# Low parts of the FFN weights of an eight-core encoder trunk: thirty moved from GpSimd to VectorE, one the other way

**Profile.** How to read it: one execution, slowest core, us unless ns; L and a number is a source line. 1 busy time by engine, 2 the same in 40 slices (tenths; PEclk the granted TensorE clock), 3 DMA queues, 4 the chain that set the end, 5 groups by cost and what they waited for, 6 DMA issues and landing times.

```text
span 733.3 us, 10787 instructions; the slowest of 8 cores (723.1 to 733.3 us)
## 1 busy us (share of the span) xinstructions
PE 699.8 (95%) x3426; PEld 560.7 (76%) x3426; DVE 467.3 (64%) x565; ACT 347.9 (47%) x499; POOL 202.0 (28%) x125
## 2 busy tenths in 40 slices
PE   7999999999999999999969999999999869999995
PEld 5687878787787778787747988899966657788884
DVE  3531466654520567657874698588665678988883
ACT  4641455446242655435614455363434682766650
POOL 0055510000254400001123225232034292544420
PEclk9999999999999999999969999999999988888887
DMA  8950399624431422246446688877509479899940
GB/s 254 271 180 29 116 144 163 162 86 145 144 130 43 143 62 84 85 145 218 147 156 201 204 269 257 268 229 224 181 5 249 150 207 305 252 320 337 322 151 29
DMA packets 35733, 129.52 MB, mean 177 GB/s; under 512 B 4080, under 2 KB 4288, under 8 KB 35680
## 3 DMA queue, kind: packets, MB, share of 16 engines
q1 hardware_dynamic: 32256, 116.73, 49.3%
q0 software_dynamic: 3008, 11.62, 9.3%
q10 hardware_dynamic: 416, 0.50, 0.3%
HBM read 124.50 MB, written 4.33 MB: 176 GB/s over the span
## 4 chain that ended last, share of the span: by engine, by line
PE 85%; DVE 6%; ACT 3%; issue 3%; DMA 2%; DVEq 0%; ACTq 0%; SPq 0%
PE bank L570 16%; PE bank L571 16%; PE bank L572 16%; PE bank L1362 8%; PE bank L1465 5%; PE bank L1467 4%; PE bank L1466 4%; PE bank L1363 4%; DVE WL L541 3%; PE bank L647 2%; PE bank L787 2%; ACT WH L532 2%; PE bank L759 2%; DMA raw<-in_x 1%; PE bank L791 1%
## 5 line engine op out<-in xcount | busy, mean ns | idle before, releaser
L541 DVE TENSOR_TENSOR WL<-raw,WH 128x1024 fp32r<-128x1024 f32 x125 | 201.5, 1646 | 74.6 <-ACT WH L532 74.4
L532 ACT ACTIVATE WH<-raw 128x1024 fp32r<-128x1024 f32 x157 | 156.2, 1050 | 28.3 <-DMA raw<-in_weights 24.7
L551 POOL TENSOR_TENSOR WL<-raw,WH 128x1024 fp32r<-128x1024 f32 x32 | 83.9, 2628 | 160.3 <-ACT WH L532 160.3
L570 PE MATMUL bank<-WH,XB 128*128 128x512 f32 (+1 forms) x280 | 117.6, 420 | 10.7 <-DVE WL L541 8.7
L571 PE MATMUL bank<-WL,XB 128*128 128x512 f32 (+1 forms) x280 | 114.3, 408 | 0.0
L572 PE MATMUL bank<-WH,XB 128*128 128x512 f32 (+1 forms) x280 | 114.1, 408 | 0.0
L541 DVE TENSOR_TENSOR XRL<-raw,XRH 128x1024 fp32r<-128x1024 f32 x28 | 36.9, 1324 | 92.7 <-ACT XRH L532 92.7
L570 PE MATMUL bank<-WH,XRH 128*128 128x512 f32 x224 | 90.3, 403 | 0.6 <-DVE WL L541 0.6
L571 PE MATMUL bank<-WL,XRH 128*128 128x512 f32 x224 | 88.8, 397 | 0.0
L572 PE MATMUL bank<-WH,XRL 128*128 128x512 f32 x224 | 88.7, 396 | 0.0
L1362 PE MATMUL bank<-XB,WH 128*128 128x416 f32 x288 | 87.4, 368 | 0.2 <-DVE HB L1405 0.2
(11 more groups left out here) (207 smaller groups left out, 1043.2 us busy)
## 6 DMA issues: line engine op xcount, KB each, us to landing
raw<-in_weights SPq DMA_DIRECT2D x157, 512.0 KB, 6.3
raw<-in_hist SPq DMA_DIRECT2D x28, 512.0 KB, 5.7
bias_raw<-in_weights SPq DMA_DIRECT2D x15, 512.0 KB, 13.5
out_raw<-in_weights SPq DMA_DIRECT2D x8, 512.0 KB, 13.0
bias_scratch<-AO POOLq DMA_DIRECT2D x1, 3712.0 KB, 41.1
R<-in_weights SPq DMA_DIRECT2D x6, 512.0 KB, 10.8
side_raw<-in_weights SPq DMA_DIRECT2D x6, 512.0 KB, 11.1
gainB<-in_ln_gain POOLq DMA_DIRECT2D x4, 512.0 KB, 6.1
```

Of the source, the lines that this page charges most:

```text
L532: nc.scalar.activation(hi, raw_of(u), ACT.Copy).then_inc(hi_done, 1)
L541: nc.vector.tensor_tensor(lo, raw_of(u), hi.bitcast(F32), ALU.subtract)\
L551: nc.gpsimd.tensor_tensor(lo, raw_of(u), hi.bitcast(F32), ALU.subtract)\
L570: nc.tensor.matmul(to, sh, wh, start=one, stop=False)
```

**Timings so far.**

| | before |
|---|---|
| profiled execution, its own time | 734.97 us |
| span of the slowest core | 733.3 us |
| granted TensorE clock, cores 0 and 1 / others | 0.955, 0.953 / 0.983 to 0.987 |
| TensorE matmul busy | 699.8 us (95%) |
| VectorE busy | 467.3 us (64%) |
| ScalarE busy | 347.9 us (47%) |
| GpSimd busy | 202.0 us (28%) |
| chain of waits, TensorE / VectorE / ScalarE | 85% / 6% / 3% |

**Task.**

```python
def swiglu(x, w_in, w_out):
    gate, up = jnp.split(x @ w_in, 2, axis=-1)
    return (jax.nn.silu(gate) * up) @ w_out          # D_FF = 2816

for layer in range(DEPTH):                           # DEPTH = 2
    mix = hgrn2_mixer(...) if layer < N_A else swa_sink_mixer(...)
    h = layer_norm(ALPHA * h + mix, ln_gain[layer, 0], ln_bias[layer, 0])
    h = layer_norm(ALPHA * h + swiglu(h, w_ffn_in[layer], w_ffn_out[layer]),
                   ln_gain[layer, 1], ln_bias[layer, 1])
    if layer == N_A - 1:
        k_flat, v_flat = jnp.split(h @ w_kv, 2, axis=-1)
return h[:, N_META:]
```

**Patch.** Before, 15 units of each FFN had their low parts made on GpSimd: in stream order within the FFN, numbers 9 and 11 and every fourth from 15 on (counted from 0; the exception for an input unit of FFN 2's second step names number 5, which is in neither set). After, only number 1 of FFN 2, the second input unit of its first step, is on GpSimd; all the others are on VectorE. The places in the code where units are split, the buffers and the rest of GpSimd's work (key/value, query and output projections among it) are as before.

```diff
@@ def lo_on_gpsimd(u):
     if u[0] not in ("in", "out"):
         return False
     n = WEIGHT_NO[u] - WEIGHT_NO[("in", u[1], 0, 0)]
-    if u[:3] == ("in", 1, 1) and u[3] == 1:
-
-        return False
-    return n in (9, 11) if n < 12 else n % 4 == 3
+    return u[1] == 1 and n == 1
```

**After the run.** New time over old: 1.014, so slower.

The kernel after took 743.48 us in the median of 4 runs (739.85 to 744.73), against 741.72 us for the kernel before in the same comparison. The ratio is 1.014 with a 95% interval of 1.010 to 1.019: slower by 1.4%, where 7 us less had been forecast. The ratio leaves out disturbed runs, among them two of the four of the kernel before (748.42 and 812.53 us), whose core clocks are not on record.

A forecast was written before the change was run, and what follows sets the result against it. The prediction took TensorE to bound the kernel where the change acts, and summed about 3.4 + 2 + 2 = 7 us off the profiled 735 us to 728 us. It predicted 729 us, range 714 to 750 us.

The forecast's parts named there:

- A moved low part costs VectorE 1.2 us and frees as much, so VectorE ends no busier.: Both FFNs: each moved low part adds 1.2 us to VectorE and removes a delay of about as much or more.
- The 3.26 us wait goes, the second stays, 3.4 us saved.: FFN 1's start: TensorE's first wait goes, its 2.65 us second stays with a 1.2 us low part more ahead; 3.4 us saved.
- The clock falls less long, 1 to 4 us more.: FFN 1's start: 1 to 4 us saved beyond the 3.4 us, where TensorE's clock falls less long.
- At FFN 2's start about 2.7 us less, of which 1 is taken back.: VectorE's three low parts (8.17 us) become two, about 2.7 us less; GpSimd's later work on the other may cost 1 us.
- Inside FFN 2 only cores at full clock gain.: Inside FFN 2 the slowest core gains nothing, with TensorE busy 20 us of 20 at a granted clock of 0.81.
- Sum.: Whole kernel: about 3.4 + 2 + 2 = 7 us off the profiled 735 us, giving 728 us.

**Why the prediction was wrong.**

The prediction had the kernel 7 us quicker; it was 1.4% slower (ratio 1.014, 1.010 to 1.019; 743.5 us).

**The main cause: TensorE's two waits at the start of FFN 1 became one, and soon after it at least one pair of cores fell to a granted clock of 0.81, through nearly all the rest of FFN 1.** Before, TensorE waited 3.3 us, worked some 4 us and waited 2.7 us. After, it waits once, 5.4 us. The low clock and its cost are read from the trace and the clocks; that the merged wait brings it on rests on how often it came in kernels with the wait and without. In each of the 4 runs after, some cores had a mean clock of 0.942 to 0.947; in the profiled one that is 0.81 from 385 to 547 us on cores 6 and 7. Cores so hit need 739.6 us (median), those of the same kernel at full clock 721.9 us: 17.7 us. Before, the slowest core of 20 of 34 runs had 0.81 in FFN 2 only, and the cores of that kind needed 732.4 us (median). Between these two medians lie 7.2 us of the 10 us that the ratio stands for (0.014 of 735 us); besides, 8 of 34 runs before had no core at 0.81 at all, and after none of 4. Three other kernels bear on how often cores with a mean clock of 0.95 or less come:
- With only the two output units of FFN 1's first steps moved, the same single wait appears, all 4 runs have such cores, and the kernel takes 1.022 (1.017 to 1.028) of the time before, more than the whole change costs.
- With those two left on GpSimd and all else of the change done, the two waits are back, and 3 of 4 runs have no such core.
- With nothing moved at all and the two waits made one of 9.8 us, the kernel took 758.5 us in the median against 733.4 us, and 4 of 5 runs had such cores, against 5 of 34 of the kernel before. None of these four has a trace, and in the fifth no core fell.

What stays open is what decides it in a given run and on a given core. All eight cores of the profiled execution after waited 4.7 to 5.8 us, and two fell. Filling the wait with idle matmuls left such cores in 1 of 6 and 2 of 10 runs of the full change (8 of 8 without the filling, loads held back or not), but in 4 of 5 where only the two units had moved. Nor is a spell at 0.50 needed: with the wait filled and the loads held back one core went to 0.81 in FFN 2 straight from 1.00. The merged wait makes the low clock far more frequent; it is neither sufficient in every run nor shown to be the only thing that brings it.

The Trainium skill, page "TensorE: Matmul & The Clock Gate", section "Seeing it yourself", describes a peak-current limiter that holds a die at 13/16 of the full clock, 0.81, soon after a third core of it starts dense matmuls. The level agrees with 0.81 here.
**The second cause: GpSimd's loads.** The prediction took GpSimd's subtractions away and looked at nothing else in its program. They had stood ahead of its loads (the gain and bias of a norm, the attention bias) and held them back to 395 and 449 us. After, all go out between 369 and 379 us, beside the loads of the weights. ScalarE then waits up to 4.3 us for a weight ahead of the hidden copy that TensorE needs, and TensorE waits 2.0 to 5.9 us near 400 us on four of the eight cores, and 1.0 us or less on the others. With the two units back on GpSimd, so that the clock in FFN 1 is mostly spared, this wait is 2.3 to 5.7 us on all eight, and the loss left is 0.8% (ratio 1.008, 1.006 to 1.010); the wait's own share in it isn't measured apart, as more cores have 0.81 in FFN 2 there too (18 of 32 against 70 of 272). The two causes don't simply add: with the loads held back alone, the wait near 400 us is gone but every core of the profiled execution is at 0.81 in FFN 1 and the kernel takes 752.6 us against 735.1. With the loads held back and the first wait filled, the ratio is 0.997 (0.994 to 1.001): the loss is gone.

Step by step, what the prediction said:
- *A moved low part costs VectorE 1.2 us and frees as much, so VectorE ends no busier.* Right. From 640 to 700 us core 4 was busy 53.43 us before, with 27.10 us of GpSimd beside it, and 53.44 us after, with none and 12 more instructions. The Trainium skill, page "SBUF — State Buffer", section "SBUF: two separate sides", says that VectorE and GpSimd share a port pair which a VectorE instruction with two SBUF inputs and a GpSimd one that reads SBUF take in turn, each for its whole length. The trace agrees, with 5.48 us for a subtraction beside two of GpSimd's that took 4.71 us together, and 1.22 us alone.
- *The 3.26 us wait goes, the second stays, 3.4 us saved.* Right in size, not in shape. On core 4 the first output product began at 375.29 us, against 378.92 before, 3.6 us earlier; but the second wait didn't stay as it was, it grew from 2.9 to 5.5 us.
- *The clock falls less long, 1 to 4 us more.* This is the step that failed, and it had the wrong sign. It valued the wait's effect on the clock by the time at 0.50 alone (which did get shorter, 13.7 us on core 1 before and 6.8 us on core 6 after) and left out that the clock can be lower for 162 us afterwards, which costs 17.7 us. The 0.81 clock in FFN 2 was in the profile before, and nothing was made of what had brought it on there.
- *At FFN 2's start about 2.7 us less, of which 1 is taken back.* The wait for VectorE fell from 6.2 to 2.9 us (7 of 8 cores). GpSimd's one unit took back more than 1 us: TensorE's wait for the norm grew from 0.9 to 2.6 us on core 2, as VectorE's subtractions in front of the norm are held up by it.
- *Inside FFN 2 only cores at full clock gain.* They did: with FFN 2 alone changed they need 721.6 against 726.0 us, and the kernel takes 1.0016 of the time before (0.9996 to 1.0035), as more cores than before have the 0.81 clock in FFN 2 (64 of 88 against 70 of 272).
- *Sum.* The 7 us are real for a core at full clock once the loads are held back and the wait is filled: 718.5 against 726.0 us. In the change as it was made such a core is 4.1 us quicker, and it isn't the core that sets the time.

**What to carry to other kernels.**

A wait isn't worth only its length: two short waits with work between them can be cheaper than one of the same sum, if a lower clock follows the long one more often. So read the clock of every core in the stretches behind each wait, and not only that of the slowest. And before work is taken off an engine, look at what stands behind it in that engine's program: loads that it had held back will go out early, at a time that nobody chose.

**What was not expected of the hardware.**

- The 0.81 clock came in pairs of neighbouring cores (0 and 1, 2 and 3, and so on), other pairs in other runs of the same kernel: in all 348 pairs of the 87 runs with clocks on record, both cores fell in the same class of mean clock.
- In FFN 1 it began and ended at nearly fixed times. On the 14 cores that had it in three profiled executions it set in at 383.7 to 386.0 us and ended at 546.0 to 547.0 us, 160 to 163 us later; on core 6 of the kernel after TensorE was still busy as it ended (10 of 10 us from 540 to 550 us). The clock had come back from 0.50 to 1.00 between 378.0 and 384.2 us. In FFN 2 it set in within 16 us of such a return, on one core with no 0.50 at all, and lasted to the end of the dense work.
- Full DMA engines during the wait aren't needed for it: it hit all 8 cores where their share there was 0.33, and one pair where it was 0.83.
- It costs more in FFN 1 than in FFN 2: 17.7 us against 9.1 us in the kernel after (739.6 and 731.0 against 721.9). There it lasts longer, 162 us against 104 to 108 us. The rate of matmuls falls by 12% in both, not by 19%: 307 against 350 in 60 us of FFN 1, 236 against 268 in 60 us of FFN 2, with TensorE busy throughout.
